# Up-projections as seven block products, and a down-projection in three blocks, in a two-layer decoder trunk

## The diff under test

The up-projection's products 1 to 10 of each layer are computed by Strassen's scheme in Winograd's form: tokens, input features and the gate and up columns are each cut in two, and seven block products replace eight. A block product is 4 steps of 128 rows, 2 column tiles and 3 passes of 256 moving tokens: 24 matmuls, 168 for one of these up-projections. VectorE makes four sums of weight blocks for each (T1 to T4, each 128x1024) and once in a layer four sums of activation blocks (S1 to S4). The seven operand sets are 14 chunks: GpSimd makes the lo part of 12, VectorE of two (set B22). Partial results are kept in SBUF (evac) and added to by VectorE. Product 0 stays as it was. Raw weights come in units of 512 KB, in a ring of six; operands have a ring of six chunks. Products go in blocks of 4, 4 and 3, and each block's 8, 8 or 6 tiles go through both halves of the down-projection, which are added to the residual block by block.

```diff
+BLOCKS = ((0, 4), (4, 8), (8, 11))
+G_TILES = 8
+OP_RING, UNITS_RING = 6, 6
+SETS = 7
+SET_B11, SET_T1, SET_T2, SET_B21, SET_T3, SET_B22, SET_T4 = range(SETS)
+UNIT_B11, UNIT_B12, UNIT_B22, UNIT_B21 = range(4)
+SUM_T1, SUM_T3, SUM_T2, SUM_T4 = range(4)
+HALF_K, HALF_S = 4, SEQ // 2
...
-g += [(f"up{l}_{n}", KT, 2, 2) for n in range(FT // 2)]
-g += [(f"dn{l}_0", FT, 0, 4), (f"dn{l}_1", FT, 0, 4)]
+for b, (n0, n1) in enumerate(BLOCKS):
+    g += [(f"up{l}_{n}", 2 * SETS, 5, 5) if n else (f"up{l}_{n}", KT, 2, 2) for n in range(n0, n1)]
+    g += [(f"dn{l}_{half}_{b}", 2 * (n1 - n0), 0, 4) for half in (0, 1)]
...
+units = at("units", [P, UNITS_RING, 2 * COLS], F32, G + 65536)
+ext = at("ext", [P, 2, 2, COLS], F32R, o_raw)
+t1_sum = at("t1_sum", [P, HALF_K, SEQ], F32, o_fm)[:, :, HALF_S:]
+evac = at("evac", [P, 4, 2, HALF_S], F32, o_v)
...
+def split_by_vector(c):
+    return doubled(GROUP_OF[c][0]) and set_of(c)[1] == SET_B22
...
+    for c in POOL_SPLITS:
+        hi, lo = op_pair(c)
+        pool.wait_ge(w_rounded, c + 1)
+        nc.gpsimd.tensor_tensor(lo, full_of(c), hi.bitcast(F32), ALU.subtract).then_inc(w_split, 1)
...
-        for n in range(UP_FIRST):
-            product(f"up{l}_{n}", fm, SEQ, True, early=0 if n else RING * l,
-                    ready=last_tile_turned(1, 1) if l and not n else None)
-        with pe.Fori(0, UP_PAIRS) as m:
-            for n in (UP_FIRST, UP_FIRST + 1):
-                product(f"up{l}_{n}", fm, SEQ, True, m=m)
-        product(f"dn{l}_0", (g_hi, g_lo), SEQ, False, ready=lambda k: pe.wait_ge(g_ready, l * FT + k + 1))
-        product(f"dn{l}_1", (g_hi, g_lo), SEQ, False, by_tile=(l, 2))
+        def s_part(i):
+            return lambda k: (s_hi[:, i, k, :], s_lo[:, i, k, :])
+        def fm_part(k0, h):
+            return lambda k: [x_[:, k0 + k, h * HALF_S:(h + 1) * HALF_S] for x_ in fm]
+        def doubled_product(n):
+            name = f"up{l}_{n}"
+            x_bank_, z_bank, y_bank = (begin(name) + i for i in (0, 1, 2))
+            def one(s, b, operand, fresh):
+                for k in range(HALF_K):
+                    c = CHUNK0[name] + 2 * s + k // 2
+                    if k % 2 == 0:
+                        split_done(pe, c)
+                    for j in (0, 1):
+                        cols = slice(2 * P * (k % 2) + P * j, 2 * P * (k % 2) + P * (j + 1))
+                        last = passes(ps[:, b, HALF_S * j:HALF_S * (j + 1)], k, HALF_K, [w_[:, cols] for w_ in w_pair(c)],
+                                      operand(k), True, clear=(fresh and j == 0))
+                    if k % 2:
+                        last.then_inc(w_used, 1)
+            one(SET_B11, x_bank_, fm_part(0, 0), True)
+            pe.wait_ge(s_ready, 4 * l + 1)
+            one(SET_T1, z_bank, s_part(0), True)
+            pe.wait_ge(evac_a, ACT_BEFORE[name] + 1)
+            pe.wait_ge(s_ready, 4 * l + 2)
+            one(SET_T2, x_bank_, s_part(1), False)
+            one(SET_B21, y_bank, fm_part(HALF_K, 0), True)
+            pe.wait_ge(evac_a, ACT_BEFORE[name] + 3)
+            pe.wait_ge(s_ready, 4 * l + 3)
+            one(SET_T3, x_bank_, s_part(2), False)
+            pe.wait_ge(s_ready, 4 * l + 4)
+            one(SET_B22, z_bank, s_part(3), False)
+            pe.wait_ge(evac_d, DVE_BEFORE[name] + 2)
+            one(SET_T4, x_bank_, fm_part(HALF_K, 1), False)
+        product(f"up{l}_0", fm, SEQ, True, early=RING * l, ready=last_tile_turned(1, 1) if l else None)
+        for b, (n0, n1) in enumerate(BLOCKS):
+            for n in range(max(n0, 1), n1):
+                doubled_product(n)
+            def tiles_ready(k):
+                pe.wait_ge(g_ready, l * FT + 2 * (n0 + k // 2) + 2)
+            product(f"dn{l}_0_{b}", (g_hi, g_lo), SEQ, False, ready=tiles_ready)
+            product(f"dn{l}_1_{b}", (g_hi, g_lo), SEQ, False, by_tile=(l, 2) if b == len(BLOCKS) - 1 else None)
...
+    def unit_op_ready(c):
+        name, s, _ = set_of(c)
+        q0 = UNIT0[name]
+        if not doubled(name):
+            act.wait_ge(unit_landed[(q0 + s) % UNITS_RING], unit_lands(q0 + s))
+        elif s in (SET_B11, SET_B21, SET_B22):
+            q = q0 + {SET_B11: UNIT_B11, SET_B21: UNIT_B21, SET_B22: UNIT_B22}[s]
+            act.wait_ge(unit_landed[q % UNITS_RING], unit_lands(q))
+        else:
+            act.wait_ge(summed, sums_before(name) + {SET_T1: SUM_T1, SET_T2: SUM_T2, SET_T3: SUM_T3, SET_T4: SUM_T4}[s] + 1)
+    def round_chunk(c):
+        if CHUNKS[c]:
+            act.wait_ge(w_landed[PLAIN_AT[c] % RING], LANDED[c])
+        else:
+            unit_op_ready(c)
         if used_before(c):
-            act.wait_ge(w_used, used_before(c) + PAIR_CHUNKS * m)
-        nc.scalar.activation(w_pair(c)[0][:, :n], w_raw[:, s, :n], ACT.Copy).then_inc(w_rounded, 1)
+            act.wait_ge(w_used, used_before(c))
+        if first_in_raw(c):
+            split_done(act, max(e for e in PLAIN if e < c))
+        nc.scalar.activation(op_pair(c)[0], full_of(c), ACT.Copy).then_inc(w_rounded, 1)
...
+        def up_evac(n, rest):
             name = f"up{l}_{n}"
-            act.wait_ge(w_used, CHUNK0[name] + KT + PAIR_CHUNKS * m)
-            for j in (0, 1):
-                if n:
-                    act.wait_ge(evac_d, DVE_BEFORE[name] - 1 + j + PAIR_EVACS * m)
-                nc.scalar.activation(silu[:, j, :], bank(name, j), ACT.Silu).then_inc(evac_a, 1)
-            for j in (0, 1):
-                act.wait_ge(evac_d, DVE_BEFORE[name] + j + 1 + PAIR_EVACS * m)
-                nc.scalar.activation(tile_of(g_hi, 2 * n + j, m), gf[:, j, :], ACT.Copy).then_inc(g_hi_ready, 1)
-        for n in range(UP_FIRST):
-            round_weights(CHUNK0[f"up{l}_{n + 1}"] + RING - 1)
-            up_evac(n)
-        with act.Fori(0, UP_PAIRS - 1) as m:
-            for n in (UP_FIRST, UP_FIRST + 1):
-                for k in range(KT):
-                    round_chunk(CHUNK0[f"up{l}_{n}"] + RING - 1 + k, m)
-                up_evac(n, m)
-        rounded[0] = CHUNK0[f"up{l}_{FT // 2 - 2}"] + RING - 1
-        for n in (FT // 2 - 2, FT // 2 - 1):
-            round_weights(CHUNK0[f"up{l}_{n}"] + KT + RING - 1)
-            up_evac(n)
+            c0 = CHUNK0[name]
+            def kept(s, i, b, evacs, tiles):
+                product_done(name, s)
+                act.wait_ge(evac_d, evacs)
+                act.wait_ge(g_ready, tiles)
+                nc.scalar.activation(evac[:, i, :, :], doubled_bank(name, b), ACT.Copy).then_inc(evac_a, 1)
+            def rounded_half(h):
+                act.wait_ge(evac_d, DVE_BEFORE[name] + 4 + h)
+                nc.scalar.activation(half_tiles(g_hi, n, h), evac[:, 3 * h, :, :], ACT.Copy).then_inc(g_hi_ready, 1)
+            earlier, tiles = DVE_AFTER[f"up{l}_{n - 1}"], l * FT + 2 * n
+            round_weights(c0 + 2 + OP_RING)
+            rest()
+            kept(SET_B11, 0, 0, earlier, tiles - (n > 1))
+            round_weights(c0 + 4 + OP_RING)
+            kept(SET_T1, 1, 1, earlier, tiles - (n > 1))
+            round_weights(c0 + 6 + OP_RING)
+            kept(SET_T2, 2, 0, earlier, tiles - (n > 1))
+            round_weights(c0 + 8 + OP_RING)
+            act.wait_ge(evac_d, DVE_BEFORE[name] + 1)
+            nc.scalar.activation(evac[:, 0, :, :], evac[:, 0, :, :], ACT.Silu).then_inc(evac_a, 1)
+            round_weights(c0 + 10 + OP_RING)
+            round_weights(c0 + 12 + OP_RING)
+            rounded_half(0)
+            product_done(name, SET_T4)
+            act.wait_ge(g_ready, tiles)
+            nc.scalar.activation(evac[:, 3, :, :], doubled_bank(name, 0), ACT.Silu).then_inc(evac_a, 1)
+            return lambda: rounded_half(1)
+        def s_rounding(i):
+            act.wait_ge(s_summed, 4 * l + 4)
+            nc.scalar.activation(s_hi[:, i, :, :], s_full[:, i, :, :], ACT.Copy).then_inc(s_rounded, 1)
+        first = CHUNK0[f"up{l}_0"]
+        round_weights(first + RING)
+        for k in range(KT):
+            round_weights(first + RING + k)
+            if k in (3, 4, 5, 6):
+                s_rounding(k - 3)
+        up_evac_first()
+        rest = lambda: None
+        for b, (n0, n1) in enumerate(BLOCKS):
+            for n in range(max(n0, 1), n1):
+                rest = up_evac(n, rest)
+            c = CHUNK0[f"dn{l}_0_{b}"]
+            round_weights(c + OP_RING)
+            rest()
+            rest = lambda: None
+            round_weights(CHUNK0[f"dn{l}_1_{b}"] + 2 * (n1 - n0))
...
+        def sums_first(n):
+            name = f"up{l}_{n}"
+            before = sums_before(name)
+            unit_there(name, UNIT_B11)
+            unit_there(name, UNIT_B12)
+            if n == 1:
+                dve.wait_ge(w_used, CHUNK0[f"up{l}_0"] + HALF_K)
+            else:
+                split_done(dve, CHUNK0[f"up{l}_{n - 1}"] + 2 * SET_T1 + 1)
+            nc.vector.tensor_tensor(t1_sum, whole_unit(name, UNIT_B12), whole_unit(name, UNIT_B11), ALU.subtract).then_inc(summed, 1)
+            unit_there(name, UNIT_B22)
```

(167 more changed lines are left out.)

190 lines of the change are left out of this document (116 added, 74 removed).

## What the kernel has to compute

```python
def swiglu(x, w_up, w_down):          # x 512x1024, w_up 1024x5632, w_down 2816x1024
    h = x @ w_up
    return (jax.nn.silu(h[..., :FFN_HIDDEN]) * h[..., FFN_HIDDEN:]) @ w_down     # FFN_HIDDEN = 2816
...
        f = swiglu(x, f_w_up[layer], f_w_down[layer])
        x = layer_norm(ALPHA * x + f, ln_g[layer, 2], ln_b[layer, 2])
```

## Baseline

| what | value |
|---|---|
| time, median of 3 (lowest, highest) | 1488.68 us (1487.91, 1488.88) |
| profiled execution: span | 1485.9 us |
| TensorE (PE) busy | 1465.3 us, 99% of the span |
| weight loads (PEld) | 1227.6 us, 83% |
| VectorE (DVE) | 563.9 us, 38% |
| ScalarE (ACT) | 607.4 us, 41% |
| GpSimd (POOL) | 667.9 us, 45% |
| chain that ended last | PE 90%, DVE 5%, ACT 2%, issue, POOL and DMA 1% each |
| HBM | 98 GB/s over the span |

### One profiled run, no edit

One profiled execution on the slowest core, in us unless ns is written; L12 is line 12 of the kernel. 1 busy time (PEld: TensorE's weight loads), 2 busy tenths in 40 slices (PEclk: granted clock), 3 DMA queues, 4 the chain that ended last, 5 costly groups with the idle time before them and its releaser, 6 DMA issues.

```text
span 1485.9 us, 21216 instructions
## 1 busy us (share of the span) xinstructions
PE 1465.3 (99%) x7750; PEld 1227.6 (83%) x7750; DVE 563.9 (38%) x948; ACT 607.4 (41%) x1224; POOL 667.9 (45%) x530
## 2 busy tenths in 40 slices
PE   8999999999999999999999999999999999999998
PEld 7888888888898888888888867788888888888886
DVE  2754883833751101100123499674453101101014
ACT  3346764344343323332234398635433323323221
POOL 5543225233464454444447534543244454444452
PEclk9999999999999999999999999999999999999999
DMA  9332114221253333332234413222133333233222
GB/s 251 93 91 65 48 51 148 73 85 55 92 173 94 91 106 93 96 101 95 97 106 130 142 55 113 100 93 100 39 110 107 93 100 99 86 105 99 96 96 92
DMA packets 115714, 147.04 MB, mean 99 GB/s; under 512 B 20535, under 2 KB 74161, under 8 KB 115633
## 3 DMA queue, kind: packets, MB, share of 16 engines
q1 hardware_dynamic: 115312, 145.87, 31.8%
q0 software_dynamic: 320, 0.08, 0.0%
HBM read 143.80 MB, written 2.10 MB: 98 GB/s over the span
## 4 chain that ended last, share of the span: by engine, by line
PE 90%; DVE 5%; ACT 2%; issue 1%; POOL 1%; DMA 1%; SPq 0%; DVEq 0%; ACTq 0%
PE ps L660 82%; PE ps L665 4%; PE ps L916 1%; PE ps L870 1%; DVE h L1814 1%; POOL w_lo L623 1%; DVE y_lo L1497 1%; DMA x_res<-in_x 1%; DVE h L1821 0%; DVE ib L1805 0%; PE ps L971 0%; DVE h L1788 0%; ACT w_hi L1115 0%; PE ps L822 0%; ACT k_hi L1406 0%
## 5 line engine op out<-in xcount | busy, mean ns | idle before, releaser
L623 POOL TENSOR_TENSOR w_lo<-w_raw,w_hi 128x512 fp32r<-128x512 f32 (+2 forms) x468 | 602.2, 1295 | 788.9 <-ACT w_hi L1115 787.1
L1115 ACT ACTIVATE w_hi<-w_raw 128x512 fp32r<-128x512 f32 (+2 forms) x468 | 280.1, 612 | 543.2 <-PE ps L660 522.1
L660 PE MATMUL ps<-fm_hi,w_hi 128*128 128x512 f32 (+1 forms) x1112 | 421.8, 379 | 1.7 <-POOL w_lo L623 1.6
L660 PE MATMUL ps<-fm_hi,w_lo 128*128 128x512 f32 (+1 forms) x1112 | 419.2, 377 | 0.0
L660 PE MATMUL ps<-fm_lo,w_hi 128*128 128x512 f32 (+1 forms) x1112 | 419.1, 377 | 0.0
L660 PEld LDWEIGHTS ps<-fm_hi,w_hi 128*128 128x128 f32 x1112 | 209.2, 188 | 41.8 <-POOL w_lo L623 2.6
L660 PEld LDWEIGHTS ps<-fm_lo,w_hi 128*128 128x128 f32 x1112 | 209.2, 188 | 38.7 <-issue 0.7
L660 PEld LDWEIGHTS ps<-fm_hi,w_lo 128*128 128x128 f32 x1112 | 209.2, 188 | 38.8
L1952 DVE TENSOR_TENSOR gf<-silu,ps 128x512 f32<-128x512 f32 x44 | 28.3, 684 | 414.9 <-ACT silu L1464 397.8
L1696 DVE SCALAR_TENSOR_TENSOR x_res<-x_res,ps 128x512 f32<-128x512 f32 x48 | 31.4, 685 | 274.2 <-PE ps L660 188.8
L660 PE MATMUL ps<-w_hi,g_hi 128*128 128x512 f32 x288 | 112.0, 389 | 0.0
(11 more groups left out here) (286 smaller groups left out, 2152.4 us busy)
## 6 DMA issues: line engine op xcount, KB each, us to landing
w_raw<-in_f_w_up SPq DMA_DIRECT2D x352, 128.0 KB, 2.1
w_raw<-in_f_w_down SPq DMA_DIRECT2D x88, 256.0 KB, 2.5
w_raw<-in_x_wkv SPq DMA_DIRECT2D x48, 256.0 KB, 3.1
w_raw<-in_o_w_in SPq DMA_DIRECT2D x40, 256.0 KB, 2.6
w_raw<-in_x_wq SPq DMA_DIRECT2D x32, 256.0 KB, 2.7
w_raw<-in_x_wo SPq DMA_DIRECT2D x32, 256.0 KB, 2.8
w_raw<-in_e_w_in SPq DMA_DIRECT2D x24, 256.0 KB, 3.0
w_raw<-in_o_w_out SPq DMA_DIRECT2D x20, 256.0 KB, 2.8
```

The lines of the kernel that those rows point to most:

```text
L623: nc.gpsimd.tensor_tensor(lo[:, :n], w_raw[:, c % RING, :n], hi[:, :n].bitcast(F32), ALU.subtract).then_inc(w_split, 1)
L660: last = nc.tensor.matmul(outp, lhsT, rhs, start=(clear and k == 0 and n == 0), stop=(k == steps - 1 and n == 2), skip_group_check=True)
L1115: nc.scalar.activation(w_pair(c)[0][:, :n], w_raw[:, s, :n], ACT.Copy).then_inc(w_rounded, 1)
```

## Expected

The prediction took the path shared by VectorE and GpSimd, 21.2 us a product against TensorE's 20.0, to bound the kernel; +11, -7, +12 and +2 us made +18 us, 1507 us, 8 times in 10 within 1465 to 1535.

## Measured

Change in run time: +3.4%.

The changed kernel takes 1538.65 us (median of 4 runs, 1535.07 to 1540.82) against 1488.3 us for the kernel before beside it: slower by 50 us, ratio 1.0337, 95% interval 1.0322 to 1.0352. The profiled execution has a span of 1537.9 us against 1485.9.

A forecast was written before the change was run, and what follows sets the result against it.

The forecast's parts named there:

- the start of each layer's FFN: In product 1, making the sums of activations delays VectorE by some 6 us a layer, 12 us in all.
- What TensorE saves: In the up-projection, 168 matmuls at 0.118 to 0.120 us save 1.6 us on each of 20 products, 32 us in all.
- The two engines' shared path: In a new product, 12 splits and 14 VectorE pieces hold VectorE and GpSimd's path 21.2 us, over TensorE's 20.0.
- The price of the order: After block B21, VectorE's work before adding T3 has 5.8 us and takes about 8 beside GpSimd.
- the term of 0.8 us a product: The 14 products with a follower in their block take 22.5 us, +0.8 each, 11 us in all.
- The six products without a follower: The other six new products take 20.6 us, -1.1 each, -7 us in all.
- The borders between blocks: Block borders add 2 us to the kernel.

## Afterwards

### Why the prediction was wrong in size

The forecast was 1507 us, slower by 18 us; the kernel takes 1538.65 us, slower by 50, just outside the range of 1465 to 1535. The direction was right, and so was the mechanism up to TensorE's wait; what a wait costs was not, and the term for the start of each layer's FFN was too small.

**The main cause, as measured.** In each of the 14 doubled up-projections that are followed by another in their block, VectorE made two lo parts and the next product's two weight sums before it added the partial result T3 out of PSUM, while GpSimd was splitting weights and slowed it. TensorE waited 2.39 us for that add, and then ran for 3.41 us at 1.2 GHz in place of 2.4 GHz, which loses 1.71 us. That is 14 x (2.39 + 1.71) = 57 us, more than the 32 us that the scheme saves. With T3 added first and nothing else moved, the kernel took 1499.9 us in place of 1538.65; with GpSimd's splits at half their columns it took 1493.3 us in the old order (one run); with both, 1479.3 us (one run), faster than the 1487.3 us of the kernel before beside it, though with part of the splitting left out.

**What TensorE saves: right.** Predicted were 1.6 us for each of 20 products, from 256-column matmuls at 0.118 to 0.120 us. A product took 21.75 us before ((667.62 - 450.09) / 10), and 20.16 us where nothing held it up (a product without a follower in the changed kernel, and every doubled product with both edits): 1.6 us each, 32 us in all. Weight loads stayed hidden, at twice as many loads for the same streaming.

**The two engines' shared path: right in its sum.** The prediction put 12 splits and 14 pieces of VectorE's work at 21.2 us a product, over TensorE's 20. With T3 added first a followed product still took 21.47 us on average, with 14.5 us of waits moved to ScalarE's copies; with the splits halved as well, 20.16. The sum fits; the two holds that it is made of, 1.1 us for a split and 0.57 us for 512 columns of VectorE, were estimates, and no run measures either alone. The Trainium skill, "SBUF — State Buffer", section "SBUF: two separate sides", says that GpSimd and a VectorE operation with two SBUF inputs take the shared ports as an exclusive lock for the whole instruction and that the loser blocks. The traces agree that one waits for the other: the same 1024-column sum took 1.21 us alone and 2.31 us beside splits. The stall is milder than a lock over the time that the profile gives an instruction: two splits and two lo parts of 512 columns went by in 3.37 us in the kernel before, where 0.69 + 1.29 us for each pair in turn would be 3.96.

**The price of the order: the wait right, its consequence missed.** The prediction gave VectorE 5.8 us before the add of T3 was due and said that it would take about 8. It took 8.1 us (606.55 to 614.66, where TensorE goes on) and the wait was 2.39 us, close to that difference. From it a followed product was put at 22.5 us, 0.8 over before, 11 us in all. It took 24.30 us (607.27 - 582.99 = 24.28 and 519.29 - 494.99 = 24.30), 2.55 over before, 35.7 us in all. The step that failed is that a wait was taken to cost its own length: the term of 0.8 us a product has no slow clock in it. The slow clock after the wait added 1.71 us, 24 us over the 14 products, of the 32 us by which the forecast fell short. It was shown apart by 20 matmuls that nobody reads, put in that place: the clock stayed up and the kernel took 1519.8 us, 18.9 us less, although it had more to do.

**The six products without a follower.** Put at 20.6 us; at 20.16 they save 9.5 us, against 7 foreseen.

**The start of each layer's FFN.** Put at 6 us a layer. It was 1.2 + 5.5 us of waits and 6.83 us at half clock, of which TensorE worked through the last 4.6 or 4.7 us and so lost 2.3 us: 9.0 us a layer, 18.0 in all against 12. Here too the slow clock was left out. The mechanism was the one foreseen, VectorE's backlog from the sums of activations: its four lo parts took 5.72 us in one row, and product 0's tiles stood behind them. Letting ScalarE round earlier changed nothing (1540.0 us); with that and with product 0's tiles taken out from behind the four lo parts, on top of T3 first, the kernel took 1495.1 us, 4.8 us under T3 first alone.

**The borders between blocks.** Put at 2 us. TensorE had no wait there, and the down-projection ran at 0.225 us a matmul as before. A wait of 2.34 us for a split during layer 1's product 0, while VectorE adds up the activations, wasn't foreseen. Nor was what the last, short block does to the layer norm that follows it: TensorE has 18 matmuls of 512 columns for each tile of tokens there in place of 66, 4.1 us by an estimate at 0.227 us each, while VectorE needs 4.5 us a tile for the norm (its steps start at 1526.28 and 1530.74 us). So TensorE waits 1.9 us for it at the end of layer 0, and at the end of the kernel the last matmul is followed by 9.0 us in place of 7.2.

The measured terms are +35.7 - 9.5 + 18.0 + 2.3 + 1.9 + 1.8 = 50.2 us, against 52.0 us between the two spans. The other 1.8 us weren't traced to a place.

### What to carry to other kernels

When a cheaper scheme takes work off TensorE and puts it on VectorE and GpSimd, add up what both do on the shared SBUF path for one period of TensorE, and then look for the one result that TensorE waits for and run it before everything that is only needed later. Count a wait in a stream that was dense with its length and with the slow clock that may follow, here 1.71 us on 2.39. A stall may show at an engine that only passes on another's backlog: moving ScalarE's work gave the stall another name and did not shorten it (5.5 us for GpSimd's split, then 6.9 us for ScalarE's copy).

### What the runs showed of the hardware

- A wait of 2.39 us once in 24.3 us brought TensorE's granted clock to 0.50 for 3.41 us, 14 times out of 14 in the changed kernel and 12 times out of 14 in the one where ScalarE rounds earlier at the start. A wait of 2.33 or 2.34 us in product 0 of layer 1, which seven kernels have, was followed by such a stretch in four of them. So at about this length the wait alone doesn't settle whether the clock falls; what else does, no run shows. Waits of 1.67 and 1.18 us in neighbouring products (T3 added first) and of 0.74 us (splits halved) brought no fall at all. So a shorter wait can be worth more than its difference: from 2.39 to 0.74 us is 1.65 us of waiting and 1.71 us of clock.
- VectorE operations that read one input from PSUM (adds into evac, 60 of them, each 0.67 to 0.69 us) weren't slowed by GpSimd; those with both inputs in SBUF were (g_lo 0.68 to 1.50 us, sums of 1024 columns 1.21 to 2.32 us).
- GpSimd is slowed too: a 512-column split took 1.28 us at the least and 1.52 us on average in the doubled products of the changed kernel. With T3 added first GpSimd was busy for 60.69 of 64.40 us of three steps with 36 splits, 1.69 us each.
